# Normalized inputs of the last block in rows of 2048 bytes instead of 2112, in the same two tiles

## The chip, the cores and the metric

The kernel is one program on one NeuronCore of a Trainium2 chip. The metric is the device time of one execution in microseconds (us); the time before is the median of three runs. One profiled execution of the same kernel gives the trace that is read here.

## What is computed

The reference is a small language model: two blocks of an "even/odd" decoder on 16 meta tokens and 512 tokens, and a third block of another kind on the 512 tokens alone. Model width 1024, everything in float32. Cut to what matters here:

```python
def second_block(x, ...):                       # the last block; S = 512 tokens
    for l in range(DEPTH_2):                    # DEPTH_2 = 1
        h = rms_norm(x, attn_norm[l])
        proj = jnp.einsum('bsd,dc->bsc', h, w_in[l])
        (fq, fk, fv, ff, cu, cb, cc, mq, mk, mv, mi, mf, mo, sq, sk, sv,
         gates) = jnp.split(proj, split_points, axis=-1)
        ...                                     # four branches: attention, convolution, mLSTM, windowed attention
        merged = (g[:, :, 0] * jnp.einsum('bsw,wd->bsd', y_fox, w_fox_out[l]) + ...)
        x = x + jnp.einsum('bsd,de->bse', merged, w_merge_out[l])

        h = rms_norm(x, ffn_norm[l])
        act = jax.nn.silu(jnp.einsum('bsd,df->bsf', h, w_gate[l])) * jnp.einsum('bsd,df->bsf', h, w_up[l])
        x = x + jnp.einsum('bsf,fd->bsd', act, w_down[l])
    return x
```

The two blocks ahead of it have the same shape: a norm, projections, a mixer, a norm, a feed-forward part with a short convolution.

## The kernel before

The residual stream lies transposed in SBUF, in the tile `X`: 128 partitions (features), 8 feature blocks, 528 tokens. A float32 product is made of three matmuls in the type float32r: each operand is split into a high part and the rest, and `wh·xh + wh·xl + wl·xh` is accumulated in PSUM. All weights come from one long tensor as units: one unit is a block of 1024 inputs by 128 outputs, 376 units in all, each with a slot j = 0 to 3. Four engines work on a unit one after the other:

- SyncE loads two units by one transfer of 1 MB into `raw`.
- ScalarE copies the unit to its high part `wh` (`split_hi`, L409), as soon as TensorE has finished the unit four places earlier in the same slot.
- GpSimd computes `wl = raw - wh` (L2407).
- TensorE multiplies: for each of the 8 feature blocks k the three matmuls with moving operands `Hh[:, k]`, `Hl[:, k]`, `Hh[:, k]`. The place in the code is L308 for the four units right after a norm (`pe_first`), L371 for plain stages (`pe_units`), and L324 for units that are woven in between the matmuls of the attention branches (`three_products`).

The moving operands are the tiles `Hh` and `Hl`, each 8 rows of `T1` = 528 words per partition, so 2112 bytes a row. ScalarE writes `Hh[:, b, 0:T]` (L487, `norm_act`), VectorE writes `Hl[:, c, 0:T]` (L520, `norm_dve`). T, the number of columns, is 528 in the first parts (two matmuls of 264 columns each), 516 in the feed-forward part of the second block (2 x 258, or one of 512 columns from word 4 on where the first four aren't needed), and `T2` = 512 in the whole last block: one matmul of 512 columns, a full bank of PSUM. In the last block these tiles are read by 103 units: 8 at L308, 67 at L371 (3 right after the first norm, 24 of gates, 40 of the feed-forward's first products) and 28 woven ones at L324, each with 24 matmuls, so 2472 matmuls.

Other products of the last block read their moving operands elsewhere. The second products of each feed-forward part, and the outputs of the four branches, read `Yh` and `Yl` through `YBLK[T]`, whose rows have exactly T words:

```python
YBLK = {T: (lambda part, T=T: part[:, 0:(KB if T == T1 else 10) * T].rearrange("p (b t) -> p b t", t=T))
        for T in (T1, T2)}
```

So at T = 512 these rows are 2048 bytes, at T = 528 they are 2112 bytes. The product after the merge reads `arena_r`, in rows of 2048 bytes too.

Within a partition the tiles follow each other in the order in which they are declared. In the program's list of addresses `Hh` starts at byte 33408, `Hl` at 50304, `Yh` at 67200, `Yl` at 87680, `wh` at 124544, `wl` at 140928; each of these leaves 128 when divided by 256. A row of 2112 bytes is 8 x 256 + 64, so rows 0, 1, 2, 3 of `Hh` and `Hl` start at 128, 192, 0 and 64 over a multiple of 256, and rows 4 to 7 repeat that. The rows of the `arena_r` product start at 172224 + 2048 n and 188608 + 2048 n, all at 192 over a multiple of 256. The weight operand of row k is 512 bytes long and starts at `wh` or `wl` + 4096 j + 512 k, always at 128 over a multiple of 256.

Each engine runs its own instruction stream in the order of the code, and semaphores order them. Nothing in the schedule depends on the rows' length.

Of the kernel before, what the change touches and what calls it, by code (L numbers as in the profile page):

```python
# [14 lines left out]
KB = D // P  # L15
# [149 lines left out]
def program(nc, xT, w_all, params, consts, extra, sinks, relb1, relb2, scratch, out):  # L165
    ctx = ExitStack()
    with ctx:
        def sb(name, shape, dt=F32):
            return ctx.enter_context(nc.sbuf_tensor(name, shape, dt))
# [7 lines left out]
        ps = ctx.enter_context(nc.psum_tensor("ps", [P, 8, 512], F32))  # L177
        X = sb("X", [P, KB, T1])
        Hh, Hl = sb("Hh", [P, KB, T1], F32R), sb("Hl", [P, KB, T1], F32R)
        YW = 10 * 512  # L180
        with nc.sbuf_tensor("Yf", [P, 2 * YW], F32) as Yf:
            pass
# [12 lines left out]
        def param(name, c=0, rows=P):  # L195
            a = PARAMS[name][0] + c
            return par[0:rows, a:a + 1]
# [73 lines left out]
        def unit(stage, b, i=0):  # L271

            u = stage.first + b
            return u % 4, i * stage.advance + (u // 4 + 1)
# [15 lines left out]
        def pe_first(pe, units, T, before=None, both=False):  # L290


            js, ns = unit(*units[3])
            for group in [(k, units[:3]) for k in range(KB)] + [(k, units[3:]) for k in range(KB)]:
                k = group[0]
                if len(group[1]) == 3:
                    h_ready.take(pe, "pe")
                for stage, b in group[1]:
                    j, n = unit(stage, b)
                    if k == 0:  # L300
                        pe.wait_ge(split_ready[j], n)
                        if len(group[1]) == 1:
                            rms_std.take(pe, "pe")
                        elif stage.first + b >= 4:
                            pe.wait_ge(acc_free[j], n - 1)
                    for part, (w, x) in enumerate(((wh, Hh), (wh, Hl), (wl, Hh))):
                        for h, (c0, c1) in enumerate(spans(T, b)):
                            mm = pe.matmul(ps[:, 2 * j + h, 0:c1 - c0], w[:, j, k, :], x[:, k, c0:c1],  # L308
                                           start=(k == 0 and part == 0), stop=(k == KB - 1 and part == 2))
                    if k == KB - 1:  # L310
                        mm.then_inc(unit_done[j], 1)
                if k == NORM_AT and len(group[1]) == 3:
                    if before is not None:
                        before.take(pe, "pe")
                        pe.wait_ge(cst_landed, 16)
                    else:
                        pe.wait_ge(acc_free[js], ns - 1)
                    norm_pe(pe, T, js, both)
# [9 lines left out]
        def woven_group(pe, u, k, bank, before, x=None, last=KB - 1, T=T1):  # L328

            j, n = u % 4, u // 4 + 1  # L330
            if k == 0:
                pe.wait_ge(split_ready[j], n)
                pe.wait_ge(acc_free[before % 4], before // 4 + 1)
            mm = three_products(pe, bank, j, k, x if x else (Hh, Hl), k, k == 0, k == last, T)
            if k == last:
                mm.then_inc(unit_done[j], 1)

# [15 lines left out]
        def pe_units(pe, stage, T, src=None, blocks=tuple(range(KB)), groups=None, only=None, start=0, ready=None):  # L353


            sh, sl = src if src else (Hh, Hl)

            def body(i):
                for b in (range(stage.units) if only is None else only):
                    j, n = unit(stage, b, i)  # L360
                    pe.wait_ge(split_ready[j], n)
                    if stage.first + b >= 4:
                        pe.wait_ge(acc_free[j], n - 1)
                    gs = groups(b) if groups else [(0, (sh, sl), list(enumerate(blocks)))]
                    for bank, (sh_, sl_), ks in gs:
                        for at, (k, blk) in enumerate(ks):
                            if ready is not None and b == 0:
                                pe.wait_ge(y_ready.sem, ready + k + 1)
                            for part, (w, x) in enumerate(((wh, sh_), (wh, sl_), (wl, sh_))):
                                for h, (c0, c1) in enumerate(spans(T, b)):  # L370
                                    mm = pe.matmul(ps[:, 2 * j + h + bank, 0:c1 - c0], w[:, j, k, :],  # L371
                                                   x[:, blk, c0:c1], start=(at == 0 and part == 0),
                                                   stop=(at == len(ks) - 1 and part == 2))
                    mm.then_inc(unit_done[j], 1)

            if stage.trips == 1:
                body(0)
            else:
                with pe.Fori(start, stage.trips) as i:
                    body(i)  # L380
# [67 lines left out]
        def norm_views(T, both=False):  # L448
            cut = Cut()
            sq, total = cut(4 * T, a=4), cut(T)  # L450
            return (sq, total) + ((cut(4 * T, a=4), cut(T)) if both else ())
# [20 lines left out]
        def norm_act(act, stage, T, off, gain, first, then=None, both=False):  # L472

            views = norm_views(T, both)
            if stage is not None:
                act.preload_act_table_set("natural_log_exp_and_others")
            for b in range(KB):
                if stage is None and b == 2:
                    for j in (2, 3):
                        split_hi(act, j, 16)  # L480
                if stage is None:
                    act.wait_ge(x_landed[b // 2], 16)
                else:
                    j, n = unit(stage, b % 4, b // 4)
                    act.wait_ge(acc_free[j], n)
                x = X[:, b, off:off + T]
                n_hi.by(act.activation(Hh[:, b, 0:T], x, ACT.Copy, scale=param(gain, b)))  # L487
                if stage is not None:
                    split_hi(act, j, (n + 1) * 16)
                if b >= 4:  # L490
                    sq_used.take(act, "act")
                ins = act.activation(views[0][:, b % 4], x, ACT.Square)  # L492
                if both:
                    ins = act.activation(views[2][:, b % 4], x, ACT.Square, scale=param("g_final", b))
                sq_made.by(ins)
            sq_used.take(act, "act", 4)
            j, _ = unit(*first)
            rms_sum.take(act, "act")
            rs = rs_view(T)
            if stage is None:  # L500
                rms_std.by(act.activation(cols(rs, T), acc(j, T), ACT.Sqrt, bias=eps[:, 0:1], scale=1.0 / D))
            elif both:
                rsqrt(act, sig["rs_first"], first_rs(), acc(j, T), eps[:, 0:1], 1.0 / D)
                sig["rs_mean"].take(act, "act")
                rsqrt(act, sig["rs_second"], rs, rs, eps[:, 0:1], 1.0 / D)
            else:
                rsqrt(act, rms_std, cols(rs, T), acc(j, T), eps[:, 0:1], 1.0 / D)
            if then is not None:
                act.preload_act_table(then)

        def norm_dve(v, stage, T, off, gain, first, both=False):

            views = norm_views(T, both)
            for b in range(KB + 1):
                if b < KB and stage is not None:
                    residual_unit(v, stage, T, off, b // 4, b % 4)
                if b:
                    c = b - 1
                    n_hi.take(v, "dve")
                    h_ready.by(v.scalar_tensor_tensor(out=Hl[:, c, 0:T], in0=X[:, c, off:off + T],  # L520
                                                      scalar=param(gain, c), in1=Hh[:, c, 0:T].bitcast(F32),
                                                      op0=ALU.mult, op1=ALU.subtract))
                    sq_made.take(v, "dve")
                    for sq, total in ((views[0], views[1]), (views[2], views[3]))[:1 + both] if both else (views,):
                        if c:
                            ins = v.tensor_tensor(total, total, sq[:, c % 4], ALU.add)
                        else:
                            ins = v.tensor_copy(total, sq[:, 0])
                        if both and total is views[1]:
                            dve.by(ins)  # L530
                    sq_used.by(ins)
                    sq_used.last(v)
# [2116 lines left out]
```

## Time and profile before

| | |
|---|---|
| median of 3 runs | 2517.4 us (2516.98 to 2519.9) |
| the profiled execution's own time | 2517.28 us |
| its span, first to last instruction | 2515.5 us |
| mean granted clock of TensorE over the span | 0.995 of full |
| TensorE busy (matmuls) | 2460.4 us, 98% |
| the other engines busy | VectorE 43%, ScalarE 34%, GpSimd 36% |

"Busy" is the share of the span in which an engine has an instruction in work. Matmuls overlap: one of 512 columns is shown with about 390 ns, but the next one starts some 230 ns after it. So the cost of a matmul in a stream is read from a window: its length divided by the number of matmuls that start in it. A window that is cut at the start of one matmul and at the start of another counts one matmul more than its length holds, since the one at its edge still reaches into it.

### The profile page before, as it was taken

The numbers are of one execution on the slowest core, as the hardware profiler recorded it, in microseconds if no ns is written. First come the engines' busy times: TensorE is split into PE (matmuls) and PEld (weight loads), VectorE is DVE, ScalarE is ACT, GpSimd is POOL, SyncE is SP. The second block draws the span as 40 slices with busy tenths as digits, with TensorE's granted clock in tenths as the row PEclk, the third lists the DMA queues.
The fourth block names the chain that finished last, engine by engine and source line by source line (L and its number), as shares of the span: only waits on it lengthen the run. The fifth ranks groups of instructions, "written<-read, shape, count | busy, mean of one in ns | idle before, by whom it ended". The sixth has DMA issues, their size and how long they took to land.

```text
span 2515.5 us, 37967 instructions
## 1 busy us (share of the span) xinstructions
PE 2460.4 (98%) x15346; PEld 2111.0 (84%) x15346; DVE 1082.0 (43%) x1682; ACT 867.4 (34%) x1317; POOL 916.3 (36%) x382
## 2 busy tenths in 40 slices
PE   7999998999999999999999999999999999999999
PEld 6887788999999998787998988776666888888887
DVE  3784533464452522222572525443475335522222
ACT  4223423432221334544332223444444333322222
POOL 3321123344444442111454444532323544444443
PEclk9999999999999999999999999999999999999999
DMA  4221112222222221110222222321122232322222
GB/s 165 68 68 35 52 53 94 70 96 87 97 84 86 98 101 55 37 49 18 84 100 101 89 95 97 104 75 60 62 66 79 101 117 90 108 89 98 100 91 93
DMA packets 33997, 208.23 MB, mean 83 GB/s; under 512 B 3770, under 2 KB 7124, under 8 KB 9816
## 3 DMA queue, kind: packets, MB, share of 16 engines
q1 hardware_dynamic: 29552, 202.00, 23.4%
q10 hardware_dynamic: 4328, 4.54, 0.6%
q8 instruction: 90, 1.47, 0.2%
q14 instruction: 27, 0.22, 0.0%
HBM read 204.40 MB, written 2.12 MB: 82 GB/s over the span
## 4 chain that ended last, share of the span: by engine, by line
issue 61%; POOL 22%; PE 16%; POOLq 1%; DMA 0%; ACT 0%; ACTq 0%; DVE 0%; DVEq 0%
POOL wl L2407 22%; PE ps L371 14%; PE ps L308 1%; PE ps L324 1%; POOLq L2406 0%; DMA arena<-in_extra 0%; POOLq L2411 0%; DMA scratch<-arena 0%; PE ps L763 0%; ACT Hh L487 0%; ACT arena L492 0%; ACTq L728 0%; ACT wh L409 0%; PE ps L467 0%; ACTq L729 0%
## 5 line engine op out<-in xcount | busy, mean ns | idle before, releaser
L2407 POOL TENSOR_TENSOR wl<-raw,wh 128x1024 fp32r<-128x1024 f32 x376 | 916.0, 2439 | 1582.6 <-ACT wh L409 1582.6
L409 ACT ACTIVATE wh<-raw 128x1024 fp32r<-128x1024 f32 x376 | 395.2, 1054 | 808.5 <-PE ps L371 513.6
L371 PE MATMUL ps<-Hl,wh 128*128 128x264 f32 (+2 forms) x1736 | 486.9, 329 | 0.0
L371 PE MATMUL ps<-Hh,wl 128*128 128x264 f32 (+2 forms) x1736 | 485.6, 328 | 0.0
L371 PE MATMUL ps<-Hh,wh 128*128 128x264 f32 (+2 forms) x1736 | 485.0, 328 | 0.0
L371 PEld LDWEIGHTS ps<-Hh,wh 128*128 128x128 f32 x1736 | 293.1, 188 | 31.6
L371 PEld LDWEIGHTS ps<-Hh,wl 128*128 128x128 f32 x1736 | 292.6, 189 | 29.9
L371 PEld LDWEIGHTS ps<-Hl,wh 128*128 128x128 f32 x1736 | 292.0, 188 | 30.3
L324 PE MATMUL ps<-Hh,wh 128*128 128x264 f32 (+1 forms) x1056 | 284.6, 334 | 3.2 <-DVE arena L343 2.9
L324 PE MATMUL ps<-Hh,wl 128*128 128x264 f32 (+1 forms) x1056 | 259.9, 310 | 0.0
L324 PE MATMUL ps<-Hl,wh 128*128 128x264 f32 (+1 forms) x1056 | 259.7, 310 | 0.0
L371 PE MATMUL ps<-Yh,wh 128*128 128x512 f32 (+1 forms) x848 | 254.2, 340 | 1.5 <-POOL wl L2407 0.8
L371 PE MATMUL ps<-Yl,wh 128*128 128x512 f32 (+1 forms) x848 | 254.0, 339 | 0.0
L371 PE MATMUL ps<-Yh,wl 128*128 128x512 f32 (+1 forms) x848 | 253.7, 339 | 0.0
L324 PEld LDWEIGHTS ps<-Hh,wh 128*128 128x128 f32 x1056 | 174.4, 191 | 41.6 <-issue 31.0
L442 DVE TENSOR_TENSOR X<-ps,X 128x512 f32 (+4 forms) x96 | 66.9, 697 | 328.7 <-PE ps L371 290.7
L324 PEld LDWEIGHTS ps<-Hh,wl 128*128 128x128 f32 x1056 | 173.0, 191 | 10.1
L324 PEld LDWEIGHTS ps<-Hl,wh 128*128 128x128 f32 x1056 | 173.4, 191 | 9.1 <-issue 2.4
L371 PEld LDWEIGHTS ps<-Yh,wh 128*128 128x128 f32 x848 | 146.4, 189 | 19.4 <-DVE Yl L894 1.1
L371 PEld LDWEIGHTS ps<-Yl,wh 128*128 128x128 f32 x848 | 146.3, 189 | 17.1
L371 PEld LDWEIGHTS ps<-Yh,wl 128*128 128x128 f32 x848 | 146.1, 189 | 17.1
L614 DVE SCALAR_TENSOR_TENSOR arena<-arena,par 128x528 f32<-128x528 f32 (+1 forms) x44 | 107.7, 2447 | 6.6 <-DVE arena L612 3.4
(256 smaller groups left out, 2905.4 us busy)
## 6 DMA issues: line engine op xcount, KB each, us to landing
raw<-in_w_all SPq DMA_DIRECT2D x188, 1024.0 KB, 4.8
X<-in_xT SPq DMA_DIRECT2D x4, 528.0 KB, 9.6
arena<-scratch ACTq DMA_DIRECT2D x2, 1024.0 KB
arena<-in_extra ACTq DMA_DIRECT2D x2, 528.0 KB
out<-X SPq DMA_DIRECT2D x1, 1024.0 KB, 4.2
out<-X SPq DMA_DIRECT2D x4, 256.0 KB, 2.0
arena<-in_extra ACTq DMA_DIRECT2D x2, 264.0 KB
cst<-in_consts SPq DMA_DIRECT2D x1, 448.0 KB, 11.3
```

The source lines that it names most:

```text
L308: mm = pe.matmul(ps[:, 2 * j + h, 0:c1 - c0], w[:, j, k, :], x[:, k, c0:c1], start=(k == 0 and part == 0), stop=(k == KB - 1 and part == 2))
L324: mm = pe.matmul(ps[:, bank + h, 0:c1 - c0], w[:, j, k, :], x_[:, blk, c0:c1], start=(first and part == 0), stop=(last and part == 2))
L371: mm = pe.matmul(ps[:, 2 * j + h + bank, 0:c1 - c0], w[:, j, k, :], x[:, blk, c0:c1], start=(at == 0 and part == 0), stop=(at == len(ks) - ...
L409: act.activation(wh[:, j], raw[:, j // 2, :, P * (j % 2):P * (j % 2) + P], ACT.Copy).then_inc(hi_split, 1)
L442: v.tensor_tensor(x, acc(j, T), x, ALU.add).then_inc(acc_free[j], 1)
L614: dve.by(v.scalar_tensor_tensor(out=c1[:, mm], in0=gs[:, mm, skip + 1:T + 1], scalar=w[mm][1], in1=c1[:, mm], op0=ALU.mult, op1=ALU.add))
L2407: pool.tensor_tensor(wl[:, j], raw[:, j // 2, :, P * (j % 2):P * (j % 2) + P], wh[:, j].bitcast(F32), ALU.subtract).then_inc(split_ready[j ...
```

## The change

A helper gives the view of `Hh` and `Hl` for a number of columns. For 528 and 516 columns it is the tile as it was. For 512 columns it lays 8 rows of 512 words, one behind the other, over the front of the same tile. Every reader and writer of the normalized inputs takes its view from the helper. The instructions of every engine, their order, their sizes and their waits are the same as before; only the start addresses of rows 1 to 7 differ, in the last block. There they are now `Hh` + 2048 k and `Hl` + 2048 k, at 128 over a multiple of 256.

```diff
         Hh, Hl = sb("Hh", [P, KB, T1], F32R), sb("Hl", [P, KB, T1], F32R)
+        def normed(T):
+            return [h if T != T2 else h.rearrange("p b t -> p (b t)")[:, 0:KB * T2].rearrange("p (b t) -> p b t", t=T2)
+                    for h in (Hh, Hl)]
+
...
             js, ns = unit(*units[3])
+            xh, xl = normed(T)
...
-                    for part, (w, x) in enumerate(((wh, Hh), (wh, Hl), (wl, Hh))):
+                    for part, (w, x) in enumerate(((wh, xh), (wh, xl), (wl, xh))):
...
-            mm = three_products(pe, bank, j, k, x if x else (Hh, Hl), k, k == 0, k == last, T)
+            mm = three_products(pe, bank, j, k, x if x else normed(T), k, k == 0, k == last, T)
...
-            sh, sl = src if src else (Hh, Hl)
+            sh, sl = src if src else normed(T)
...
-                n_hi.by(act.activation(Hh[:, b, 0:T], x, ACT.Copy, scale=param(gain, b)))
+                n_hi.by(act.activation(normed(T)[0][:, b, 0:T], x, ACT.Copy, scale=param(gain, b)))
...
+            xh, xl = normed(T)
...
-                    h_ready.by(v.scalar_tensor_tensor(out=Hl[:, c, 0:T], in0=X[:, c, off:off + T],
-                                                      scalar=param(gain, c), in1=Hh[:, c, 0:T].bitcast(F32),
+                    h_ready.by(v.scalar_tensor_tensor(out=xl[:, c, 0:T], in0=X[:, c, off:off + T],
+                                                      scalar=param(gain, c), in1=xh[:, c, 0:T].bitcast(F32),
                                                       op0=ALU.mult, op1=ALU.subtract))
```

## Rows read from the trace of the kernel before

**Rows 1.** The page: span, busy time, and the chain that ended last.

```profile
span 2515.5 us, 37967 instructions
...
PE 2460.4 (98%) x15346; PEld 2111.0 (84%) x15346; DVE 1082.0 (43%) x1682; ACT 867.4 (34%) x1317; POOL 916.3 (36%) x382
...
issue 61%; POOL 22%; PE 16%; POOLq 1%; DMA 0%; ACT 0%; ACTq 0%; DVE 0%; DVEq 0%
```

**Rows 2.** TensorE's waits, 1601 to 2515 us: total, times, longest.

```profile
PE ps L810 <- DVE Yl L894: 3.8, 5, 1.0
PE ps L810 <- ACT arena L848: 3.3, 2, 2.6
PE ps L798 <- DVE arena L875: 1.2, 2, 0.9
PE ps L308 <- DVE arena L541: 1.1, 1, 1.1
...
PE ps L324 <- POOL wl L2407: 0.9, 1, 0.9
```

**Rows 3.** Matmuls by shape, 1601.4 to 2514 us: count | busy, mean ns.

```profile
L371 PE MATMUL ps<-Hl,wh 128*128 128x512 f32 x536 | 212.0, 396 | 0.0
...
L371 PE MATMUL ps<-Hh,wh 128*128 128x512 f32 x536 | 210.5, 393 | 0.0
...
L324 PE MATMUL ps<-Hh,wh 128*128 128x512 f32 x224 | 99.6, 445 | 0.0
...
L308 PE MATMUL ps<-Hh,wh 128*128 128x512 f32 x64 | 26.1, 408 | 1.1 <-DVE arena L541 1.1
```

**Rows 4.** Windows, with busy time by engine: units from `Yh`, `Hh`, and `Hh` (gates).

```profile
core 0: us, PE busy (x) PEld busy (x) DVE busy (x) ACT busy (x) POOL busy (x), PEclk, DMA share, GB/s
2374.57:2412.65 38.08, 38.08 (x169) 31.53 (x168) 4.84 (x7) 7.44 (x7) 16.74 (x7) 1.00 0.32 110
2418.22:2479.38 61.16, 61.16 (x265) 49.59 (x264) 19.43 (x21) 17.41 (x22) 26.42 (x11) 1.00 0.28 101
...
2203.24:2236.60 33.36, 33.36 (x146) 27.05 (x145) 11.60 (x12) 10.02 (x13) 14.40 (x6) 1.00 0.27 94
```

**Rows 5.** L371, `Hh,wh`, rows 0 to 4 of one unit: shortest/median/longest ns.

```profile
L371 PE MATMUL ps<-Hh,wh x1: 388/388/388, 2418.2 to 2418.2; 128*128 128x512 f32 x1
L371 PE MATMUL ps<-Hh,wh x1: 396/396/396, 2418.9 to 2418.9; 128*128 128x512 f32 x1
L371 PE MATMUL ps<-Hh,wh x1: 395/395/395, 2419.6 to 2419.6; 128*128 128x512 f32 x1
L371 PE MATMUL ps<-Hh,wh x1: 391/391/391, 2420.3 to 2420.3; 128*128 128x512 f32 x1
L371 PE MATMUL ps<-Hh,wh x1: 388/388/388, 2421.0 to 2421.0; 128*128 128x512 f32 x1
```

**Rows 6.** The same unit's `Hl,wh` of row 0, and all of `Yl,wh`, 2300 to 2500 us.

```profile
L371 PE MATMUL ps<-Hl,wh x1: 398/398/398, 2418.4 to 2418.4; 128*128 128x512 f32 x1
...
L371 PE MATMUL ps<-Yl,wh x94: 389/389/397, 2369.3 to 2499.3; 128*128 128x512 f32 x94
```

**Rows 7.** Windows of 264-column units in rows of 2112 bytes: `Hh`, then `Yh`.

```profile
552.37:605.23 52.86, 52.86 (x434) 52.86 (x433) 34.44 (x34) 15.23 (x19) 22.71 (x10) 1.00 0.25 87
605.23:628.72 23.49, 23.49 (x194) 23.49 (x193) 4.16 (x6) 4.79 (x5) 9.58 (x4) 1.00 0.31 98
```

**Rows 8.** Windows of other 512-column units: `arena_r`; then `Hh` from word 4 on.

```profile
2130.27:2146.75 16.48, 16.48 (x73) 13.52 (x72) 15.67 (x13) 8.66 (x12) 10.24 (x4) 1.00 0.38 127
1265.49:1276.67 11.18, 11.18 (x50) 9.04 (x49) 9.73 (x10) 3.42 (x5) 5.78 (x3) 1.00 0.43 161
```

**Rows 9.** Windows: the woven part of the last block; two stretches at the lower clock.

```profile
1643.37:1975.00 331.63, 320.60 (x1520) 223.50 (x1519) 156.78 (x392) 145.22 (x297) 97.12 (x41) 0.98 0.20 67
...
1735.50:1739.00 3.50, 3.50 (x13) 2.69 (x12) 0.42 (x1) 1.32 (x2) 0.00 (x0) 0.51 0.46 194
1909.60:1916.50 6.90, 6.21 (x21) 4.65 (x18) 0.29 (x1) 5.89 (x11) 0.00 (x0) 0.51 0.46 154
```

**Rows 10.** The writers of the 512-column rows, 1601 to 2515 us.

```profile
L520 DVE SCALAR_TENSOR_TENSOR Hl<-X,par,Hh 128x512 fp32r<-128x512 f32 x10 | 14.5, 1452 | 0.1
L487 ACT ACTIVATE Hh<-X,par 128x512 fp32r<-128x512 f32 x9 | 6.5, 722 | 23.3 <-DVE X L442 23.3
```

## The prediction

> **What bounds the kernel now.** I read the page first: TensorE has a matmul in work for 98% of the span, the other engines for under half of it [rows 1]. The chain that ended last is mostly "issue", GpSimd and TensorE, and names no transfer of weight: it goes through whichever engine was followed back, so it doesn't say what a matmul in a stream is worth. For that I took TensorE's waits in the last block. From 1601 us to the end the longest kinds are 3.8, 3.3, 1.2, 1.1 and 0.9 us in total [rows 2], some 13 us of 914 with the short ones. So the last block runs at the pace at which TensorE's matmuls follow each other, and a change of that pace goes to the end nearly whole.
>
> Then the pace itself, by windows cut at the starts of units [rows 4]. Seven units from `Yh`/`Yl`, rows of 2048 bytes: 38.08 us for 7 x 24 = 168 matmuls, **226.7 ns each**, 5.44 us a unit. Eleven units from `Hh`/`Hl` some 40 us later, rows of 2112 bytes: 61.16 us for 264, **231.7 ns each**, 5.56 us a unit. Six units of gates from `Hh`/`Hl`: 33.36 us for 144, again 231.7. All three at full clock (1.00), all with 512 columns. The weights don't make the difference: the faster window has the higher rate of weights (110 GB/s against 101 and 94), and GpSimd, the last to touch a unit's weights, is busy 16.74 / 7 = 2.4 us of each unit's 5.44.
>
> What does? The durations inside one `Hh` unit tell it: for rows 0 to 4 they are 388, 396, 395, 391 and 388 ns [rows 5]. Row 4 repeats row 0, and with steps of 2112 bytes rows 0 and 4 are those that start at the same place within 256 bytes, 128. The `Yl` matmuls, whose rows all start at 128, have 389 as shortest and as median [rows 6]. So the pace goes by where a row starts within 256 bytes, or by the way from one start to the next, and the change takes both away.
>
> Two more comparisons. At 264 columns, both tile pairs lie in rows of 2112 bytes, and there they are equal: 52.86 us for 9 units of 48 matmuls, 122.4 ns each, from `Hh`; 23.49 us for 4 units, 122.3 ns, from `Yh` [rows 7]. So it isn't the tile, its distance to the weights, or the distance between the two tiles (16896 bytes for H, 20480 for Y). And `arena_r`, with 2048-byte rows that all start at 192: 16.48 us for 72 matmuls, 228.9 ns; the rows of `Hh` that begin four words later (144, 208, 16, 80): 11.18 us for 48, 232.9 ns [rows 8]. Even rows help, and at 128, where the weights also start, they help most.
>
> **The change part by part.** It adds and removes no instruction, transfer or wait. Three things move.
>
> 1. *The 2472 matmuls of the last block that read `Hh` and `Hl`.* Their number is 3 x (536 + 224 + 64) [rows 3]. The new rows start at 128 over a multiple of 256, all of them, as those of `Yh` do. I take the pace of `Yh`: 231.67 - 226.67 = 5.0 ns each, 0.12 us a unit. Bounds: nothing, if the difference belongs to the tiles; 5.0 ns is the other end, since no steady stretch of 512 columns is faster than `Yh`'s.
>    - 67 units at L371, back to back in steady stretches with no wait: 67 x 0.12 = 8.0 us, whole on the path.
>    - 8 units at L308: 0.96 us at most. The norm's sum is started after row 5 of the first three units, and the fourth unit waits for the chain that it starts, so the 27 matmuls that follow the sum give nothing: 27 x 5 ns, twice, is 0.3. I take 0.7.
>    - 28 woven units at L324: 3.4 us at most. The woven window has 331.63 us with 320.60 busy [rows 9], so 11 us in which TensorE waits for VectorE's and ScalarE's chains in the attention branches, some 13 times. Ahead of each such wait the filler's gain is given back: the filler between two steps is 9 to 24 matmuls, 0.05 to 0.12 us, so 0.7 to 1.6 us. I take 1.1 off, and keep 2.3. Bounds: 0 and 3.4.
> 2. *The writers.* ScalarE's `Hh` rows take 722 ns, VectorE's `Hl` rows 1452 ns on average in the last block [rows 10], 16 of each. They lie beside the matmuls of the stage before, at about 5.5 us a row; even 10% on each VectorE row, 16 x 0.15 us, is hidden under a TensorE that has 3 us to spare per row. Only the last row of a norm could show: 2 x 0.15 us, if at all. I take 0.
> 3. *What is behind the matmuls.* ScalarE's split and GpSimd's remainder for the unit four places on start 0.12 us earlier per unit; the `Yh` window shows that all of it runs at 5.44 us a unit with room to spare [rows 4]. The first `Y` unit after an `H` stage, and the reverse, have some 20 ns of change-over; about eight such places, 0.1 us more.
>
> Sum: 8.0 + 0.7 + 2.3 + 0.1 = 11.1 us. Against the profiled execution's own time, 2517.28 (its span and 1.8 us around it), which is 0.1 below the median, that gives 2506.2; I say **2506.0**. With every unit paid in full it is 12.5 and 2504.8; with nothing from the woven units 8.8 and 2508.5.
>
> A rule speaks against all this. The rows show 226.7 and 231.7 ns for the same 512 columns [rows 4]. The Trainium skill, "TensorE: Matmul & The Clock Gate", section "Back-to-back issue gap", gives the gap of matmuls from the columns and the clock alone, N / 2.4 + 2.5, about 216 ns at 512. By that rule the change is worth 0 and the time stays at 2517.3; the trace disagrees with it here, both in size and in there being two paces at one column count.
>
> **The rivals.**
>
> *Nothing happens (0.07).* The difference would belong to `Yh` and `Yl` as places, not to their rows. For it: no stretch of the trace reads `Hh` in rows of 2048 bytes. Against it: equal paces at equal rows [rows 7], and the repeat after four rows [rows 5]. Time 2517.3. The instructions are as they were, so that the change doesn't do what it says is no case of its own.
>
> *Part of it (0.07).* Even rows would help, but not to `Yh`'s pace, since `Hh` and `Hl` now stand 512 bytes apart within 2048 and `Yh` and `Yl` don't. At `arena_r`'s pace, 2472 x (231.67 - 228.9) = 6.8 us, 2510.5. Worse: in row 0, which stays where it is, `Hl` takes 398 ns against the 388 of `Hh` [rows 5, 6]. The mean duration falls from 394 to 389 between the two paces, so pace is duration less 162 ns; the three matmuls of row 0 (388, 398, and near 389) would then make 229.7, 2472 x 2.0 = 4.9 us, 2512.4. Against it: a row's records may show what its neighbours cost, since single `Yl` matmuls have up to 397 too [rows 6], though all their rows start alike.
>
> *Slower (0.04).* Both moving rows and both weight operands now always start at the same place within 256 bytes, and the 398 ns of `Hl` in row 0 would be the mark of such a meeting. If all matmuls took 398, the pace would be 236, 2472 x 4 = 10 us, 2527. It decides from 233.7 ns a matmul on, where 0.2% is lost. Against it: in the `Yh` window everything meets in that way, and that window is the fastest.
>
> *The whole (0.82).* As summed.
>
> One thing can move any case a little. TensorE's granted clock is 1.00 nearly everywhere, and 0.51 (the 1.2 GHz level) in short stretches, as 1735.5 to 1739 and 1909.6 to 1916.5 us, behind phases of waits and narrow products [rows 9]. One such stretch of 3.4 us more or less is 1.7 us; the waits that stand ahead of them stay, so I expect the same ones.
>
> **How the numbers follow.** The likeliest case has 2504.8 to 2508.5 by its terms, and 1.7 us for the clock below it: 2503.1 to 2508.5. That holds about 0.74 of the chance. To leave out no more than 0.2 the range goes up to the case at `arena_r`'s pace, 2510.5: **2503.1 to 2510.6**. The measurement of this kernel tells about 0.2%, 5 us, from no change. Faster by more: 0.82 and most of the partial case, 0.04 (6.8 us clears the bound, 4.9 doesn't quite): 0.86. Within: 0.03 and 0.07, so 0.10. Slower: 0.04.
>
> **What would show it.** In the profile after, L371's matmuls from `Hh` and `Hl` with 512 columns should have 389 ns, all alike, and a unit 5.44 us, as in the feed-forward's second products. Everything before 1601 us should stand where it stood. The last feed-forward, from 2165 us on, should be shorter by about 44 x 0.12 = 5.3 us, the three gate stages by 24 x 0.12 = 2.9, the woven part by 2 to 3.4 and its waits longer by about 1. I am wrong if `Hl` still shows 398 in every row (partial), if the rows still repeat after four (nothing), or if the woven part takes back more than it gains.

## The result, and the profile after

The changed kernel takes 2510.86 us (median of 15 runs, 2508.68 to 2515.04), the kernel before 2518.49 in the runs beside it (15 runs, 2516.19 to 2525.68). The ratio is 0.9970, with a 95% interval of 0.9962 to 0.9978: 7.6 us faster (5.5 to 9.6). I had forecast 11.1 us less, 2506.0, and a range that ends at 2510.6. The sign was right, and so was the pace in the steady stretches; a third of the gain is missing. The forecast's sum stood on 2517.28 us for the kernel before, and beside the changed one it took 2518.49. So of the 4.9 us between 2506.0 and 2510.86, 1.2 are that base, 0.2 the rounding from 2506.2, and 3.5 the missing gain.

First the paces, after the change, in windows cut at the starts of units: eleven units from `Hh`/`Hl` in the last feed-forward, then seven from `Yh`/`Yl`. The columns are those of [rows 4].

```profile
2405.54:2465.38 59.84, 59.84 (x266) 49.55 (x264) 18.83 (x20) 16.88 (x21) 26.36 (x11) 1.00 0.27 90
2367.46:2405.54 38.08, 38.08 (x170) 31.53 (x168) 4.84 (x7) 7.43 (x7) 16.76 (x7) 1.00 0.32 110
```

59.84 us for 264 matmuls is 226.7 ns, where it was 231.7 [rows 4]; `Yh` is as it was. All matmuls of both kinds now have one duration. These are the rows of L376 (L371 before), from 2280 to 2500 us, with shortest, median and longest:

```profile
L376 PE MATMUL ps<-Hh,wh x217: 389/389/389, 2279.7 to 2470.1; 128*128 128x512 f32 x109
L376 PE MATMUL ps<-Hl,wh x217: 389/389/389, 2280.0 to 2470.4; 128*128 128x512 f32 x109
...
L376 PE MATMUL ps<-Yh,wh x107: 389/389/389, 2362.0 to 2499.4; 128*128 128x512 f32 x107
```

The 388 to 398 ns of [rows 5, 6] are gone. So in the steady stretches each matmul became as fast as forecast. Where is the rest? The last block in six windows, cut at the same matmuls in both kernels: the first norm with 7 units; the woven units; the end of the attention branches and the first outputs; the gates and outputs; the merge's product; the last norm and feed-forward. Before:

```profile
1601.44:1643.37 41.93, 40.86 (x173) 32.25 (x172) 12.63 (x16) 12.03 (x16) 17.84 (x8) 1.00 0.32 106
1643.37:1903.54 260.17, 253.13 (x1221) 169.30 (x1219) 131.70 (x355) 117.38 (x254) 66.93 (x28) 0.99 0.18 61
1903.54:1927.23 23.69, 19.70 (x93) 15.43 (x93) 10.97 (x22) 12.66 (x23) 9.75 (x4) 0.86 0.26 90
1927.23:2087.95 160.72, 160.72 (x697) 130.74 (x696) 56.87 (x65) 49.34 (x61) 78.08 (x32) 1.00 0.31 105
2087.95:2146.75 58.80, 57.87 (x253) 47.24 (x252) 42.30 (x36) 23.39 (x30) 30.36 (x12) 1.00 0.30 99
2146.75:2511.80 365.05, 365.05 (x1586) 297.70 (x1585) 104.25 (x117) 95.56 (x114) 156.72 (x65) 1.00 0.28 96
```

After:

```profile
1600.58:1641.85 41.27, 40.12 (x173) 32.22 (x172) 12.63 (x16) 12.02 (x16) 17.78 (x8) 1.00 0.32 107
1641.85:1903.25 261.40, 254.62 (x1222) 170.93 (x1220) 131.79 (x355) 117.50 (x254) 66.96 (x28) 0.97 0.18 61
1903.25:1926.93 23.68, 19.68 (x93) 15.51 (x93) 10.97 (x22) 12.66 (x23) 9.82 (x4) 0.86 0.26 90
1926.93:2084.69 157.76, 157.76 (x697) 130.63 (x696) 56.90 (x65) 49.39 (x61) 77.90 (x32) 1.00 0.32 107
2084.69:2143.48 58.79, 57.85 (x253) 47.24 (x252) 42.32 (x36) 23.39 (x30) 30.36 (x12) 1.00 0.29 98
2143.48:2503.20 359.72, 359.72 (x1586) 297.49 (x1585) 104.23 (x117) 95.50 (x114) 156.60 (x65) 1.00 0.28 97
```

The norm and its 7 units give 0.66 us, the gates 2.96, the last feed-forward 5.33: 8.95 us, and 75 x 0.12 = 9.0 was to be had there. The woven window is **1.23 us longer**, which the prediction had named as a sign of being wrong, although its 672 matmuls are faster, and its granted clock is 0.97 instead of 0.99. That is the place to look at: in this execution it has three stretches at the lower clock, 13.7 us in all. Windows cut to them, and to one in the window after it:

```profile
1666.70:1673.53 6.83, 6.83 (x15) 4.22 (x14) 0.00 (x0) 2.82 (x2) 2.23 (x1) 0.50 0.15 61
1734.97:1738.38 3.41, 3.41 (x11) 2.61 (x11) 0.42 (x1) 1.28 (x2) 0.00 (x0) 0.50 0.46 195
1851.02:1854.43 3.41, 3.17 (x15) 2.66 (x16) 2.64 (x13) 1.83 (x7) 0.00 (x0) 0.50 0.00 0
1909.05:1915.88 6.83, 6.13 (x20) 4.71 (x21) 0.29 (x1) 5.64 (x10) 0.00 (x0) 0.50 0.44 156
```

Before, the woven window has two, 6.8 us. The first is half as long as after, and at the place of the third the clock stays up:

```profile
1670.70:1674.10 3.40, 3.40 (x10) 2.63 (x9) 0.00 (x0) 1.53 (x2) 1.79 (x1) 0.50 0.00 0
1735.55:1738.96 3.41, 3.41 (x11) 2.62 (x11) 0.42 (x1) 1.27 (x2) 0.00 (x0) 0.50 0.46 192
1850.00:1854.50 4.50, 3.36 (x22) 2.30 (x23) 3.73 (x15) 2.43 (x10) 0.00 (x0) 1.00 0.00 0
```

6.9 us more at half the clock cost 3.4 us, if TensorE works through them. Add them back and the woven part's gain is 3.4 - 1.2 = 2.2 us, close to the 2.3 that I had put down. The waits are no longer than before. TensorE's, 1600 to 2507 us, after (compare [rows 2]):

```profile
PE ps L816 <- DVE Yl L900: 3.6, 5, 1.0
PE ps L816 <- ACT arena L854: 3.3, 2, 2.6
PE ps L804 <- DVE arena L881: 1.3, 2, 0.9
```

From the kernel's first matmul to the last block it takes 1591.1 to 1595.5 us in the four profiles of the two kernels, those above and before_again and after_again below, though the change touches no matmul there; this spread is why the medians, and not one profile, have to say what the whole is worth.

### The profile page after: what moved, and what is told of

Read it like the earlier page. It is cut to its first block, busy times and chain, and to the rows that moved or that the text cites. A ratio compares the mean times of both kernels' runs of the same rounds, so it can differ in the third digit from the quotient of the medians.

```text
span 2506.9 us, 37967 instructions
## 1 busy us (share of the span) xinstructions
PE 2451.8 (98%) x15346; PEld 2111.4 (84%) x15346; DVE 1082.6 (43%) x1682; ACT 867.6 (35%) x1317; POOL 916.6 (37%) x382
## 4 chain that ended last, share of the span: by engine, by line
issue 61%; POOL 22%; PE 15%; POOLq 1%; DMA 0%; ACT 0%; ACTq 0%; DVE 0%; DVEq 0%
POOL wl L2413 22%; PE ps L376 13%; PE ps L329 1%; PE ps L313 1%; POOLq L2412 0%; DMA arena<-in_extra 0%; POOLq L2417 0%; PE ps L769 0%; DMA scratch<-arena 0%; ACT Hh L492 0%; ACT arena L497 0%; ACTq L734 0%; ACT wh L414 0%; PE ps L472 0%; DVE X L447 0%
## 5 line engine op out<-in xcount | busy, mean ns | idle before, releaser
L376 PE MATMUL ps<-Hl,wh 128*128 128x264 f32 (+2 forms) x1736 | 483.3, 327 | 0.0
L376 PE MATMUL ps<-Hh,wl 128*128 128x264 f32 (+2 forms) x1736 | 483.3, 327 | 0.0
L376 PE MATMUL ps<-Hh,wh 128*128 128x264 f32 (+2 forms) x1736 | 483.0, 327 | 0.0
L376 PEld LDWEIGHTS ps<-Hh,wh 128*128 128x128 f32 x1736 | 293.0, 188 | 28.2
L376 PEld LDWEIGHTS ps<-Hh,wl 128*128 128x128 f32 x1736 | 292.3, 189 | 28.3
L376 PEld LDWEIGHTS ps<-Hl,wh 128*128 128x128 f32 x1736 | 292.1, 188 | 27.6
L376 PE MATMUL ps<-Yh,wh 128*128 128x512 f32 (+1 forms) x848 | 254.0, 339 | 1.5 <-POOL wl L2413 0.8
L376 PE MATMUL ps<-Yl,wh 128*128 128x512 f32 (+1 forms) x848 | 253.9, 339 | 0.0
L376 PE MATMUL ps<-Yh,wl 128*128 128x512 f32 (+1 forms) x848 | 253.6, 339 | 0.0
L376 PEld LDWEIGHTS ps<-Yh,wh 128*128 128x128 f32 x848 | 146.4, 189 | 19.1 <-DVE Yl L900 1.1
L376 PEld LDWEIGHTS ps<-Yh,wl 128*128 128x128 f32 x848 | 146.1, 189 | 17.2
L376 PEld LDWEIGHTS ps<-Yl,wh 128*128 128x128 f32 x848 | 146.1, 189 | 17.0
```

## The experiments

Theories when I began: the place of a row within 256 bytes sets the pace of a 512-column matmul, by itself (A) or against the place of the weights (D); or only the change of place from matmul to matmul costs (B, C). And for the time: faster woven rows make the clock fall more often (E), or chance does (F).

### Where the rows start

The first three kernels move the even rows within the tiles, which have 128 words to spare. The edit of rows192 is shown; rows0 has 32 for both tiles, and hl192 has 0 for `Hh` and 16 for `Hl`.

```diff
-            return [h if T != T2 else h.rearrange("p b t -> p (b t)")[:, 0:KB * T2].rearrange("p (b t) -> p b t", t=T2)
-                    for h in (Hh, Hl)]
+            return [h if T != T2 else
+                    h.rearrange("p b t -> p (b t)")[:, at:at + KB * T2].rearrange("p (b t) -> p b t", t=T2)
+                    for h, at in ((Hh, 16), (Hl, 16))]
```

> The changed kernel with both tiles' rows moved by 16 words, so that every row of Hh and Hl in the last block starts at 192 over a multiple of 256 instead of 128 (rows still 2048 bytes). Theory A (the pace of a 512-column matmul goes by the place of its row within 256 bytes, with 128 the fast one): the pace of arena_r, 228.9 ns, a unit of 5.49 us at L371. Rival B (only the change of place from row to row costs, any even rows are fast): 226.7 ns, 5.44 us.

> The same with rows moved by 32 words, all at 0 over a multiple of 256. Theory A: slower than 226.7 ns by some amount; the mean over the four places was 231.7 with 2112-byte rows, so with 226.7 at 128 and 228.9 at 192 the places 0 and 64 would have 235.6 on average. Rival B: 226.7 ns, 5.44 us a unit.

> Only the rows of Hl are moved by 16 words (192), those of Hh stay at 128. Theory A (each row's own place counts): two matmuls of three at 226.7 and one at 228.9, 227.4 ns on average, 5.46 us a unit. Rival C (a step from one place to another between neighbouring matmuls costs): above 228.9 ns, a unit above 5.49 us, as two of three matmuls begin at another place than the one before.

The same eleven units of the last feed-forward, first rows192:

```profile
2419.79:2480.22 60.43, 60.43 (x266) 49.60 (x265) 19.42 (x21) 17.40 (x22) 26.47 (x11) 1.00 0.29 102
```

rows0:

```profile
2421.78:2483.38 61.60, 61.60 (x265) 49.55 (x264) 19.41 (x21) 17.39 (x22) 26.42 (x11) 1.00 0.28 100
```

hl192:

```profile
2420.96:2482.23 61.27, 61.27 (x266) 49.58 (x264) 19.42 (x21) 17.40 (x22) 26.40 (x11) 1.00 0.29 101
```

Divided by 264: 228.9, 233.3 and 232.1 ns. B falls: even rows at 0 are slower than the uneven rows of the kernel before (231.7). rows192 lands on `arena_r`'s 228.9 as A said, but hl192 is far above A's 227.4: with two matmuls of three at the fast place and one at 228.9's, the mix takes 232.1. So changing places from one matmul to the next costs too (C), here 4.7 ns a matmul. For rows at 0 and 64 A had 235.6 ns on average as what was left of the 231.7; 0 has 233.3.

### Rows against weights

The rows of `Hh` and `Hl` at 192 as in rows192, and 64 bytes ahead of the weight tiles:

```diff
+        sb("ahead", [P, 16])
         wh, wl = sb("wh", [P, 4, KB, P], F32R), sb("wl", [P, 4, KB, P], F32R)
+        sb("behind", [P, 48])
```

> Rows of Hh and Hl at 192 as in rows192, and the tiles wh and wl moved by 64 bytes as well, so that all weight operands start at 192 too; Yh and Yl stay at 128, arena_r at 192. Theory D (what counts is the place of the moving row against that of the weights): Hh/Hl 226.7 ns and arena_r 226.7, while Yh/Yl rise to 228.9 or more. Theory A (the moving row's own place counts): Hh/Hl and arena_r 228.9, Yh/Yl 226.7.

Three windows: `Hh` at 192, eleven units; `Yh` at 128, seven units; `arena_r` at 192, 72 matmuls.

```profile
2424.16:2484.00 59.84, 59.84 (x265) 49.56 (x264) 19.39 (x21) 17.40 (x22) 26.32 (x11) 1.00 0.29 102
2379.50:2418.70 39.20, 39.20 (x169) 31.43 (x168) 4.84 (x7) 7.43 (x7) 16.71 (x7) 1.00 0.32 107
2137.77:2154.09 16.32, 16.32 (x73) 13.52 (x72) 15.59 (x13) 8.66 (x12) 10.26 (x4) 1.00 0.35 125
```

226.7, 233.3 and 226.7 ns. This decides between A and D. `Hh` and `arena_r`, which had 228.9 ns at 192 with the weights at 128, have the fast pace as soon as the weights stand at 192 as well; and `Yh`/`Yl`, which nothing else touched, lose theirs. It is the distance from the weights' place, within 256 bytes, that counts. That the pattern has a period of 256 bytes follows from the steps: in the window after the change rows go on by 2048 bytes and weights by 512 inside a unit and 4096 from slot to slot, with one duration for all; the 2112-byte rows repeat after 8448 [rows 5], and 128 bytes off is not the same as 0.

Two more distances were tried, by the edit of rows192 with 4 and 48 words:

> Rows of Hh and Hl in the last block all at 144 over a multiple of 256, 16 bytes behind the weights' place. Theory D with a cost that grows with the distance: between 226.7 and 228.9 ns, a unit of 5.44 to 5.49 us. Rival H (any place but the weights' own costs a step): 228.9 ns or more.

> Rows all at 64 over a multiple of 256, 192 bytes behind the weights' place (or 64 ahead of it). Theory D: the pace of Yh and Yl in the run with the weights moved to 192, which has the same distance: 233.3 ns, 5.60 us a unit. If the own place of the row counted and not the distance, nothing ties it to that number.

rows144:

```profile
2423.75:2484.91 61.16, 61.16 (x265) 49.69 (x264) 19.44 (x21) 17.40 (x22) 26.44 (x11) 1.00 0.29 100
```

rows64:

```profile
2424.62:2486.22 61.60, 61.60 (x265) 49.43 (x264) 19.39 (x21) 17.39 (x22) 26.29 (x11) 1.00 0.28 100
```

231.7 and 233.3 ns. rows64 has the distance that `Yh` had in weights192, 192 bytes, and its pace to the tenth, as D asked. rows144 is above H's 228.9 and speaks against a cost that grows with distance: 16 bytes off costs 5.0 ns, more than 64 bytes off. Other distances weren't tried.

These six kernels ran once each, so their total times aren't compared: rows192, rows0, hl192 and weights192 took 2518.13, 2521.32, 2520.11 and 2522.84 us beside 2517.62 for the kernel before, rows144 and rows64 took 2522.80 and 2524.15 beside 2518.67. A faster pace in the steady stretches wasn't enough in rows192.

| row start minus weight start, within 256 bytes | 0 | 16 | 64 | 128 | 192 |
|---|---|---|---|---|---|
| ns a matmul | 226.7 | 231.7 | 228.9 | 233.3 | 233.3 |

The 2112-byte rows step through 0, 64, 128 and 192, on average 230.6 ns, and took 231.7. So of the 5.0 ns that the change gives, some 3.9 are the distance, and 1.1 what the table doesn't explain. The cost of changing places, seen in hl192, may be that, but it isn't shown: there two matmuls of three begin at another place than the one before, and that costs 4.7 ns a matmul; in the 2112-byte rows one of three does.

### The two halves of the change, and the clock

A switch makes the rows even in one half of the last block only. The edit of second_norm is shown, which begins with the switch at False; first_norm has True at the beginning and False here:

```diff
+        even = {}
         def normed(T):
-            return [h if T != T2 else ...
+            return [h if T != T2 or not even["rows"] else ...
...
+            even["rows"] = True
             ffn_pe(pe, 2)
...
```

ScalarE and VectorE have the same switch ahead of the last norm.

> The kernel before, run as a kernel of its own, for the spans and the granted clock of its executions beside those of the changed one. Theory E (the faster rows in the woven part make the clock fall more often, so the woven part gives back what its matmuls gain): a higher mean clock than the changed kernel, 0.995 against 0.994 or less, and fewer stretches at the lower clock. Rival F (the stretches at the lower clock fall by chance): the same spread of clocks for both. Time ratio to itself 1.000.

> The changed kernel once more, beside the kernel before on the same chip. Both theories: about 7.6 us faster than before, ratio 0.997. Theory E: the profile again has more stretches at the lower clock in the woven part (1643 to 1975 us) than the kernel before; rival F: as many or fewer, and then a woven part that is 2 to 3 us shorter.

> Rows of 2048 bytes only from the last norm on, that is for the 44 units of the last feed-forward; the woven part, the gates and everything ahead of them keep rows of 2112 bytes. Steady stretches with no waits: 44 x 0.12 = 5.3 us faster by every theory, ratio 0.998. Theory E: this part keeps all of its gain in the time, so it makes most of the whole change's 7.6 us.

> The other part alone: rows of 2048 bytes for the 59 units after the first norm of the last block (31 before and in the woven part's beginning, 28 of them woven, and 24 of gates), rows of 2112 bytes in the last feed-forward. By the pace alone 59 x 0.12 = 7.1 us faster. By the prediction, with the woven part's waits, 6.0. Theory E: only the units outside the woven part pay, 31 x 0.12 = 3.7 us, less what the clock takes, so 2 to 3 us, and the sum with the other part is the whole's 7.6 us.

The first five rows are from one chip, beside the kernel before with 28 runs, 2519.58 us. The last row is the result above, beside its own 15 runs of the kernel before. "us less" is worked out from the ratio; the medians alone give 7.2 for second_norm and 0.9 for first_norm.

| kernel | woven rows | ratio (95%) | us less | mean clock, runs |
|---|---|---|---|---|
| before, beside them | 2112 | 1 | | 0.9949, 28 |
| before_again | 2112 | 0.9996 (0.9987 to 1.0006) | 1.0 | 0.9948, 11 |
| second_norm | 2112 | 0.9978 (0.9969 to 0.9987) | 5.5 | 0.9948, 11 |
| first_norm | 2048 | 0.9996 (0.9987 to 1.0005) | 1.0 | 0.9934, 11 |
| after_again | 2048 | 0.9970 (0.9957 to 0.9982) | 7.6 | 0.9937, 6 |
| the changed kernel's 15 runs | 2048 | 0.9970 (0.9962 to 0.9978) | 7.6 | 0.9936, 15 |

second_norm has its 5.3 us, on 44 units. first_norm should have had 6 us by the prediction on 59 units (7 after the norm, 28 woven, 24 of gates), or 2 to 3 by E, and has 1.0; the interval reaches to 3.3, so it leaves E and not the 6. The two together make 6.5, which agrees with the whole's 7.6. In these six rows the clock column goes with the rows that the woven part reads: 0.9948 or 0.9949 in 50 runs with the uneven rows, 0.9934 to 0.9937 in 32 runs with the even ones. Of the 50, 43 are at 0.995 or above; of the 32, none is. One minus the clock, times the span, is an estimate of the time lost at the lower clock, if TensorE works through all of it: 2517 x 0.0051 = 12.9 us against 2509 x 0.0064 = 16.0, **3.1 us**. It is rough, since each run's clock is on record to three places, and 0.0005 of the span is 1.3 us. F falls as the explanation of the missing gain. The stretches of a single execution do vary, though: before_again's profile has 10.2 us in the woven window, 3.4 more than the first profile of the same kernel. Its woven window and that of after_again, second_norm and first_norm:

```profile
1645.09:1906.86 261.77, 254.75 (x1221) 170.20 (x1219) 131.73 (x355) 117.33 (x254) 66.91 (x28) 0.98 0.18 61
```

```profile
1646.93:1908.22 261.29, 254.53 (x1221) 170.91 (x1220) 131.76 (x355) 117.50 (x254) 66.94 (x28) 0.97 0.18 61
```

```profile
1642.66:1902.88 260.22, 253.20 (x1222) 169.27 (x1220) 131.74 (x355) 117.33 (x254) 66.92 (x28) 0.99 0.18 61
```

```profile
1645.99:1906.23 260.24, 253.20 (x1221) 169.85 (x1220) 131.85 (x355) 117.32 (x254) 66.92 (x28) 0.98 0.18 61
```

Their stretches at the lower clock add up to 10.2, 13.7, 6.8 and 10.2 us. Take half of that off each window, and for the even rows 254.4 (after_again) and 255.1 (first_norm) stand against 256.7 (before_again) and 256.8 (second_norm) for the uneven ones: 1.5 to 2.4 us at equal clock.

Why the clock falls more often is **not settled**. The stretches come at much the same phases in all profiles. Even rows as such don't do it: rows0, hl192 and rows64 have them too, at the slower paces of 232.1 and 233.3 ns, and have 6.8 us at the lower clock in their woven windows, like the first profile of the kernel before. rows192 and weights192, at 228.9 and 226.7 ns, have 20.5. That looks like the pace, but it isn't simply the pace: rows144, at the 231.7 ns of the kernel before, has 17.1. These are one profile each. What the 82 runs above show for this kernel is that even rows at the weights' place, from the first norm of the last block on, bring it about; by which way is open. first_norm changes the units around the woven ones as well, and a kernel with even rows everywhere but in the woven part wasn't run.

### More of the same, elsewhere

If the rule is right, the 22 units of 512 columns in the second block's feed-forward, 5.59 us each [rows 8], can be had at 5.44, and the 8 of the merge's product too. t516 has the first part of this edit alone; t516_arena has both, with 4156 for 4140.

```diff
         def normed(T):
+            if T == T3:
+                return [arena_r[:, at:at + KB * 576].rearrange("p (b t) -> p b t", t=576)
+                        for at in (4140, 4140 + KB * 576)]
...
+        sb("ahead", [P, 48])
         with nc.sbuf_tensor("arena_r", [P, ARENA], F32R) as arena_r:
```

> The changed kernel, and in addition the normalized inputs of the second feed-forward (T = 516) in rows of 576 words (2304 bytes) in a free part of the arena, so placed that the 512 columns from word 4 on start at 128 over a multiple of 256, like the weights. Theory D (a 512-column matmul is fastest where its row starts at the weights' place within 256 bytes): its 22 units of 512 columns fall from 5.59 to 5.44 us, 3.4 us less than the changed kernel, ratio to before 0.9956; its units of 258 columns stay at 5.80. These stages have no stretch at the lower clock and no waits, so the gain stays. Rival G (the 258-column units suffer from the new place by as much): no difference to the changed kernel, ratio 0.997.

> The same, and the arena itself begins 192 bytes later, so that the rows of the merge's product in arena_r start at 128 as well. Theory D: its 8 units fall from 5.49 to 5.44 us, 0.4 us less, too little for the time to show; the window of these units shows it. The arena's other operands move too; if the attention products had a pace that goes by place, the parts before 1600 us and the woven part would differ from the changed kernel's by more than the clock explains.

t516: ratio 0.9961 (0.9948 to 0.9974), 2509.43 us beside 2518.67. t516_arena: 0.9966 (0.9953 to 0.9979), with a mean clock of 0.9928 in its 6 runs (t516: 0.9942 in 5); one run of each is at 0.995. Both beat the kernel before; that they beat the changed kernel, the ratios alone don't tell. The windows do. From the norm's end in the second block to the last block, and one pair of 512-column units in it, for the changed kernel:

```profile
1236.27:1594.23 357.96, 357.96 (x2042) 315.08 (x2041) 173.34 (x191) 106.47 (x130) 160.48 (x65) 1.00 0.28 94
1376.51:1387.69 11.18, 11.18 (x50) 9.05 (x49) 6.55 (x7) 3.79 (x5) 4.97 (x2) 1.00 0.20 83
```

and for t516:

```profile
1241.48:1596.43 354.95, 354.95 (x2042) 314.91 (x2041) 170.98 (x191) 106.47 (x130) 160.60 (x65) 1.00 0.28 95
1380.77:1391.66 10.89, 10.89 (x50) 9.01 (x49) 6.55 (x7) 3.79 (x5) 4.95 (x2) 1.00 0.21 85
```

3.0 us less at full clock, of 3.4 expected. A pair of units takes 10.89 us, 226.9 ns a matmul: the first three behind a 258-column unit still follow each other at 230 to 233 ns, the others at 227. G falls, and two units of 258 columns take 11.60 us in both kernels, first the changed one, then t516:

```profile
1364.91:1376.51 11.60, 11.60 (x97) 11.60 (x96) 5.33 (x5) 2.12 (x2) 4.93 (x2) 1.00 0.27 91
1369.17:1380.77 11.60, 11.60 (x98) 11.60 (x97) 5.35 (x5) 2.13 (x2) 4.92 (x2) 1.00 0.28 92
```

So the narrow matmuls don't feel the place. In their windows the weight loads (PEld) are in work all the time, 11.60 of 11.60 us, against 49.55 of 59.84 at 512 columns. In t516_arena the 72 matmuls of the merge's product take 226.8 ns each (228.9 before [rows 8]):

```profile
2130.93:2147.26 16.33, 16.33 (x74) 13.52 (x73) 15.60 (x13) 8.66 (x12) 10.28 (x4) 1.00 0.34 120
```

## Why the prediction came out as it did

- *TensorE's pace bounds the last block, and little is waited for*: right in the steady stretches. The waits after are those of before, and steady stretches passed on all that their matmuls gained.
- *The pace of `Yh`, 226.7 ns, for all 2472*: right, in every steady stretch. The reason that I gave, "by where a row starts within 256 bytes, or by the way from one start to the next", was half of it: both cost, and the first is a place against the weights' place. The comparison at 264 columns [rows 7], from which I took that the tiles don't matter, couldn't tell it: in t516 matmuls of 258 columns don't feel the place at all. The conclusion held by luck.
- *67 units, 8.0 us; 8 units, 0.7; change-over 0.1*: 8.8 forecast. Measured 8.95.
- *28 woven units, 2.3 us*: at equal clock 1.5 to 2.4. The size held, the reasoning didn't: I took 1.1 us off for waits that would grow, and they didn't grow. The woven matmuls gain less each: where another one of `Hh`/`Hl` follows at full clock, some 580 of them, it starts 246.6 ns after on average, 249.1 before, so 2.5 ns less. They run in short groups between operands at other places, which by hl192 costs, but for them it wasn't tried.
- *The clock: "the waits that stand ahead of them stay, so I expect the same ones"*: **this is the step that failed.** The waits stayed and the stretches at the lower clock didn't: some 3.1 us more is lost to them per execution. I had priced one such stretch at 1.7 us, and put it only on the fast side of the range. 11.1 less 3.1 is 8.0, against 7.6 measured.
- *The writers cost nothing*: right. All 16 writes of each kind take what they took, 723 ns and 1186 on average before, 723 and 1185 after (the 1452 of [rows 10] is the mean of ten), and the norm with its 7 units has the 0.66 us that the matmuls give.
- *The rivals*: the partial case fell at its mechanism, since `Hh` and `Hl`, 512 bytes apart within 2048, run at 226.7; the time came near its 2510.5 for another reason. That no change would follow fell, and so did the slower case, whose meeting of all places is the fast arrangement.
- *The Trainium skill's gap of N / 2.4 + 2.5*, in "TensorE: Matmul & The Clock Gate", section "Back-to-back issue gap": the page states it for a single matmul by itself, and about 131 ns at 512 columns for a stream of weight loads and matmuls; the prediction took the first for the stream. The runs have five paces from 226.7 to 233.3 ns at the same 512 columns and full clock, all above both. The measurement decides.

## What to carry to other kernels

Where TensorE is the bound and streams 512 float32r columns with new weights for each matmul, let all moving rows and all weight blocks start at the same place within 256 bytes: here it added no instruction and gave 1 to 3% of the time of those matmuls in steady stretches, against the other places tried. Before trying it, compare the paces of two tiles with different row steps in one profile; here that told the pace to the tenth of a nanosecond. And when a part with waits and narrow products gets faster, don't carry its clock over from the profile before, but read it again over many runs.

## What the runs showed of the hardware

- A stream of 512-column float32r matmuls, each with its own weights, at full clock: 226.7 ns with the row at the weights' place within 256 bytes, 231.7 at 16 bytes behind it, 228.9 at 64, 233.3 at 128 and at 192. With neighbours at changing places it took 232.1 where the single places would have made 227.4.
- Units of 258 columns took 5.80 us in the changed kernel and in t516, whose rows stand at other places. At 264 columns nothing was tried: `Hh` and `Yh` lie there at the same places [rows 7].
- The granted clock was 1.00 or 0.50 in stretches of 3.4 or 6.8 us in the windows above, and how much of the woven part lay in them moved from 6.8 to 20.5 us among the profiles, with instructions that were the same in kind, number and order.
